# Last four c and u pairs of each layer as seven quarter products, with the gate run reordered

### Which function is being tuned?

```python
def rmsnorm(x, g): ...                       # x * rsqrt(mean(x*x) + eps) * g
def short_conv_mixer(cb, cc, cu, conv_w, w_out):
    z = cc * cu
    y = conv_w[2] * z + conv_w[1] * shift(z, 1) + conv_w[0] * shift(z, 2)   # causal, per feature
    return (cb * y) @ w_out
def hybrid_layer(x, ...):
    h = rmsnorm(x, norm_mix)
    cb, cc, cu, q, k, v, g, ga, gb = split(h @ w_in)
    y_conv = short_conv_mixer(cb, cc, cu, conv_w, w_conv_out)
    y_ret = retention_mixer(q, k, v, g, ...)
    merged = sigmoid(ga) * y_conv + sigmoid(gb) * y_ret
    x = x + merged @ w_o
    ...
```

### Which lines change?

Only c and u jobs 0 to 7 stay plain. Pairs 4 to 7 (c and u of one output tile) become the first four pairs of one quarter run of twelve: four of c and u, four of gb, four of b (gb now ahead of b). A c and u pair ends in `second_out * rstd_sq` and `first * that`, kept unconvolved in `Alf`. During the four gb pairs each of these tiles is convolved: ScalarE takes the first tap into `early`, VectorE adds two taps, ScalarE copies the result back. The four T sums and their parts are formed within four plain pairs instead of eight, with the scaling and the sigmoid warm-up at the first job. The multiplication of the convolved tile by `rstd` is taken out of the c and u stage; instead `Clf` (the gate ga) is multiplied by `rstd` in the MIX stage. The weights are laid out in the new order.

```diff
-JOB_B = JOB_CU + CU_JOBS
-JOB_GB = JOB_B + DT
-JOB_RET = JOB_GB + DT
+PLAIN_CU = DT // 2
+JOB_RUN = JOB_CU + 2 * PLAIN_CU
+JOB_GB = JOB_CU + CU_JOBS
+JOB_B = JOB_GB + DT
+JOB_RET = JOB_B + DT
+RUN_PAIRS = DT - PLAIN_CU + DT
+GB_STEP, B_STEP = DT - PLAIN_CU, DT - PLAIN_CU + DT // 2
...
-T_HIGH_STEPS = {6: T3, 7: T1, 8: T2, 10: T4}
+T_HIGH_STEPS = {2: T3, 3: T1, 4: T2, 5: T4}
...
@@ TensorE
-                jobs(n + JOB_CU, CU_JOBS, H_hi, H_lo, tiles + TILE_H)
+                jobs(n + JOB_CU, 2 * PLAIN_CU, H_hi, H_lo, tiles + TILE_H)
                 pe.wait_ge(t_ready, 4 * (2 * L + 1))
-                fast_run(n + JOB_B, DT)
+                fast_run(n + JOB_RUN, RUN_PAIRS)
...
@@ ScalarE
+            def first_tap(L, m):
+                at = PAR_CONV + L * PAR_LAYER + 2 * DT + m
+                act.wait_ge(bank_free, L * LAYER_JOBS + JOB_CU + 2 * m + RING + 2)
+                nc.scalar.activation(early[:, m % 2, :], Alf[:, m, :], ACT.Copy,
+                                     scale=par[:, at:at + 1]).then_inc(tap_ready, 1)
+            def keep_conv(L, m):
+                act.wait_ge(taps_added, L * (DT - PLAIN_CU) + m - PLAIN_CU + 1)
+                nc.scalar.activation(Alf[:, m, :], early[:, m % 2, :], ACT.Copy).then_inc(conv_kept, 1)
...
                     copy_first(n)
+                    if not bz and GB_STEP < j <= B_STEP:
+                        keep_conv(L, PLAIN_CU + j - 1 - GB_STEP)
                     piece_highs("S1", n)
                     if more:
                         piece_highs("A11", n + 2)
+                    if not bz and GB_STEP <= j < B_STEP:
+                        first_tap(L, PLAIN_CU + j - GB_STEP)
                     keep_third(n)
...
-                for a in range(CU_JOBS):
-                    if a + RING - 1 < CU_JOBS:
+                for a in range(2 * PLAIN_CU):
+                    if a + RING - 1 < 2 * PLAIN_CU:
                         ahead_at(n + JOB_CU + a + RING - 1)
...
-                    if a == 1:
+                    if a == 0:
                         scaled_halves(L, 0)
-                    if a == CU_JOBS - RING:
                         nc.scalar.activation(warm[:, :], ones[:, 0:1], ACT.Sigmoid)
...
@@ VectorE
+                def run_second(n):
                     j = STEP_OF[n]
+                    if j < GB_STEP:
+                        V.tensor_tensor(second_out[:, :], second_out[:, :], rstd_sq[:, :], ALU.mult).then_inc(bank_free, 1)
+                    elif j < B_STEP:
+                        gate_second(Af[:, 2 * (j - GB_STEP) + 1, :])
                     else:
+                        bz_second(2 * (j - B_STEP) + 1)
+                def run_first(n):
+                    j, src = STEP_OF[n], first_bank(n)
+                    if j < GB_STEP:
+                        V.tensor_tensor(halves(Alf[:, PLAIN_CU + j, :]), src, halves(second_out[:, :]),
+                                        ALU.mult).then_inc(bank_free, 1)
+                        fence()
...
+                def later_taps(j, part):
+                    if part or not GB_STEP <= j < B_STEP:
+                        return
...
+                    V.scalar_tensor_tensor(out=acc[:, 1:S], in0=zs[:, 0:S - 1], scalar=column(PAR_CONV + DT, L, m),
+                                           in1=acc[:, 1:S], op0=ALU.mult, op1=ALU.add)
+                    fence()
+                    V.scalar_tensor_tensor(out=acc[:, 2:S], in0=zs[:, 0:S - 2], scalar=column(PAR_CONV, L, m),
+                                           in1=acc[:, 2:S], op0=ALU.mult, op1=ALU.add).then_inc(taps_added, 1)
...
-                    else:
-                        V.tensor_tensor(Alf[:, m, :], Af[:, 4, :], rstd[:, :], ALU.mult)
...
@@ VectorE, c and u stage: the sums and low parts of T move forward
-                    if m in (1, 2, 3):
-                        t_sums(0, (T3, T2, T4)[m - 1])
-                    elif m == 4:
+                    if m == 0:
+                        t_sums(0, T3)
+                        t_sums(0, T2)
+                    elif m == 1:
+                        t_sums(0, T4)
                         t_lows(0, T3)
                         t_lows(0, T1)
-                    elif m == 5:
+                    elif m == 2:
+                        sum_low("S3", ahead)
                         t_lows(0, T2)
                         t_lows(0, T4)
...
-                mix_run(n + JOB_B, DT, b_and_gate_second, b_and_gate_first, last_convolved)
+                mix_run(n + JOB_RUN, RUN_PAIRS, run_second, run_first, later_taps)
...
@@ VectorE, MIX stage
                     dve.wait_ge(ev_ready, L * EV_LAYER + EV_MIX + 2 * (m // 2) + 2)
+                    V.tensor_tensor(Clf[:, m, :], Clf[:, m, :], rstd[:, :], ALU.mult)
+                    fence()
                     job_done(r + (JOB_MIX + m) // RING, m % RING)
```

More of the change, by code:

```diff
@@ L137 @@
 FF_RUNS = {ff_run(L, g): DT // 2 for L, g in FAST}
-MIX_RUNS = {L * LAYER_JOBS + first: pairs for L in range(DEPTH) for first, pairs in ((JOB_B, DT), (JOB_GA, DT // 2))}
+MIX_RUNS = {L * LAYER_JOBS + first: pairs for L in range(DEPTH) for first, pairs in ((JOB_RUN, RUN_PAIRS), (JOB_GA, DT // 2))}
 RUNS = {**FF_RUNS, **MIX_RUNS}
@@ L439, in build @@
         bz_high_ready = sem("bz_high_ready")
+        tap_ready = sem("tap_ready")
+        taps_added = sem("taps_added")
+        conv_kept = sem("conv_kept")
         conv_ready = sem("conv_ready")
@@ L1495, in bz_high, with mix_run @@
                 nc.scalar.activation(C_hi[:, m, :], Alf[:, m, :], ACT.Copy).then_inc(bz_high_ready, 1)
-            def mix_run(n0, pairs, gates_from, tiles, bz):
+            def first_tap(L, m):
[6 more added lines that the diff above has]
+                nc.scalar.activation(Alf[:, m, :], early[:, m % 2, :], ACT.Copy).then_inc(conv_kept, 1)
+            def mix_run(n0, pairs, gates, tiles, bz):
+                L = n0 // LAYER_JOBS
                 def gate(n, t):
-                    if STEP_OF[n] >= gates_from:
+                    if STEP_OF[n] in gates:
                         sigmoid(n, t, tiles)
@@ L1707, in _ @@
                 n = L * LAYER_JOBS
-                for a in range(CU_JOBS):
-                    if a + RING - 1 < CU_JOBS:
+                for a in range(2 * PLAIN_CU):
+                    if a + RING - 1 < 2 * PLAIN_CU:
                         ahead_at(n + JOB_CU + a + RING - 1)
                     else:
-                        first_pieces(n + JOB_B, a + RING - 1 - CU_JOBS)
-                    if a == 1:
+                        first_pieces(n + JOB_RUN, a + RING - 1 - 2 * PLAIN_CU)
+                    if a == 0:
                         scaled_halves(L, 0)
-                    if a == CU_JOBS - RING:
                         nc.scalar.activation(warm[:, :], ones[:, 0:1], ACT.Sigmoid)
@@ L1718, in _ @@
                         t_highs(L, 0, T_HIGH_STEPS[a])
-                mix_run(n + JOB_B, DT, DT // 2, Af, False)
+                mix_run(n + JOB_RUN, RUN_PAIRS, range(GB_STEP, B_STEP), Af, False)
                 for m in range(DT):
@@ L1724, in _ @@
                         first_pieces(n + JOB_GA, m + RING - 1 - DT)
-                mix_run(n + JOB_GA, DT // 2, 0, Clf, True)
+                mix_run(n + JOB_GA, DT // 2, range(DT // 2), Clf, True)
                 for m in range(DT):
@@ L2373, in gate_first @@
                     V.tensor_tensor(halves(dst), src, halves(rstd[:, :]), ALU.mult).then_inc(bank_free, 1)
-                def b_and_gate_second(n):
+                def run_second(n):
                     j = STEP_OF[n]
-                    if j < DT // 2:
-                        bz_second(2 * j + 1)
-                    else:
[L2381 to L2387, removed]
-                    else:
-                        gate_first(Af[:, 2 * j - DT, :], first_bank(n))
+                    if j < GB_STEP:
+                        V.tensor_tensor(second_out[:, :], second_out[:, :], rstd_sq[:, :], ALU.mult).then_inc(bank_free, 1)
+                    elif j < B_STEP:
+                        gate_second(Af[:, 2 * (j - GB_STEP) + 1, :])
+                    else:
+                        bz_second(2 * (j - B_STEP) + 1)
@@ new lines, in run_first @@
+                def run_first(n):
[4 more added lines that the diff above has]
+                        fence()
+                    elif j < B_STEP:
+                        gate_first(Af[:, 2 * (j - GB_STEP), :], src)
+                    else:
+                        m = 2 * (j - B_STEP)
+                        if m >= PLAIN_CU:
+                            dve.wait_ge(conv_kept, L * (DT - PLAIN_CU) + m - PLAIN_CU + 1)
+                        bz_first(m, src)
@@ new lines, in later_taps @@
+                def later_taps(j, part):
+                    if part or not GB_STEP <= j < B_STEP:
+                        return
+                    m = PLAIN_CU + j - GB_STEP
+                    acc, zs = early[:, m % 2, :], Alf[:, m, :]
```

(36 more changed lines are left out.)

### What did one profiled run look like?

The page is one execution under the profiler, slowest core; times in us unless marked ns, Lnnn a source line. Parts: engine busy times, 40 slices in busy tenths (PEclk is TensorE's granted clock), DMA queues, the critical chain, the costliest instruction groups (busy, mean ns, idle before and its releaser), DMA issues.

```text
span 2423.4 us, 36468 instructions
## 1 busy us (share of the span) xinstructions
PE 2409.6 (99%) x12952; PEld 2047.6 (84%) x12952; DVE 1524.5 (63%) x2172; ACT 1026.6 (42%) x1583; POOL 1406.9 (58%) x1690
## 2 busy tenths in 40 slices
PE   9999999999999999999999999999999999999999
PEld 7888999888998888889998889988777777888887
DVE  7897736568766768967365666648866665623333
ACT  5333445242453533334452424524577776322222
POOL 6556566656766755566666567567342335555554
PEclk9999999999999999999999999999999999999999
DMA  5223232342433432232423424343211212333332
GB/s 192 86 65 100 70 131 88 107 151 76 163 128 107 169 92 87 70 95 82 127 83 110 148 79 165 141 166 107 63 53 40 62 49 70 89 104 94 104 90 93
DMA packets 64943, 248.20 MB, mean 102 GB/s; under 512 B 7200, under 2 KB 9888, under 8 KB 63520
## 3 DMA queue, kind: packets, MB, share of 16 engines
q1 hardware_dynamic: 62496, 218.13, 28.8%
q10 hardware_dynamic: 2304, 28.17, 2.9%
HBM read 244.17 MB, written 2.10 MB: 102 GB/s over the span
## 4 chain that ended last, share of the span: by engine, by line
PE 89%; DVE 5%; ACT 2%; issue 1%; POOL 1%; DVEq 1%; DMA 1%; SPq 0%; ACTq 0%; POOLq 0%
PE ps L723 84%; PE ps L1112 1%; PE ps L1125 1%; DMA w_raw<-weights 1%; PE ps L1141 1%; DVE ps L2280 1%; PE ps L1080 1%; POOL set_lo L641 1%; POOL w_lo L620 1%; ACT set_hi L1432 1%; ACT prob L1813 1%; DVE set_lo L2287 0%; DVEq L2274 0%; PE ps L1146 0%; DVE set_lo_f L2280 0%
## 5 line engine op out<-in xcount | busy, mean ns | idle before, releaser
L620 POOL TENSOR_TENSOR w_lo<-w_raw,w_hi 128x256 fp32r<-128x256 f32 x1256 | 1048.5, 868 | 705.4 <-ACT w_hi L1365 478.6
L723 PE MATMUL ps<-H_hi,w_hi 128*128 128x512 f32 x1232 | 492.7, 400 | 0.4 <-DVE H_lo L2695 0.4
L723 PE MATMUL ps<-H_hi,w_lo 128*128 128x512 f32 x1232 | 480.4, 390 | 0.0
L723 PE MATMUL ps<-H_lo,w_hi 128*128 128x512 f32 x1232 | 479.9, 390 | 0.0
L1365 ACT ACTIVATE w_hi<-w_raw 128x1024 fp32r<-128x1024 f32 x235 | 246.5, 1054 | 355.7 <-PE ps L723 355.5
L641 POOL TENSOR_TENSOR set_lo<-w_raw,set_hi 128x256 fp32r<-128x256 f32 x264 | 224.0, 874 | 159.7 <-ACT set_hi L1432 159.7
L723 PE MATMUL ps<-A_lo,w_hi 128*128 128x512 f32 x744 | 289.8, 389 | 0.0
L723 PEld LDWEIGHTS ps<-H_hi,w_hi 128*128 128x128 f32 x1232 | 231.4, 188 | 54.3 <-issue 8.9
L723 PEld LDWEIGHTS ps<-H_lo,w_hi 128*128 128x128 f32 x1232 | 231.6, 188 | 50.0 <-issue 4.5
L723 PEld LDWEIGHTS ps<-H_hi,w_lo 128*128 128x128 f32 x1232 | 231.3, 188 | 48.8
L723 PE MATMUL ps<-A_hi,w_hi 128*128 128x512 f32 x688 | 268.6, 390 | 0.1
(11 more groups left out here) (350 smaller groups left out, 5091.3 us busy)
## 6 DMA issues: line engine op xcount, KB each, us to landing
w_raw<-weights SPq DMA_DIRECT2D x403, 512.0 KB, 3.6
mod_w<-mod_weights ACTq DMA_DIRECT2D x8, 3072.0 KB, 11.0
toeplitz<-biases SPq DMA_DIRECT2D x14, 128.0 KB, 2.2
out<-X SPq DMA_DIRECT2D x7, 256.0 KB, 2.0
X<-x SPq DMA_DIRECT2D x3, 512.0 KB, 7.8
decay_sb<-decay ACTq DMA_DIRECT2D x1, 1024.0 KB, 7.0
ctx_sb<-context ACTq DMA_DIRECT2D x1, 1024.0 KB, 13.9
X<-x SPq DMA_DIRECT2D x2, 256.0 KB, 4.1
```

Source lines behind the costliest of these rows:

```text
L620: last = nc.gpsimd.tensor_tensor(lo[:, c:c + LOW_COLS], w_raw[:, q, c:c + LOW_COLS], hi[:, c:c + LOW_COLS].bitcast(F32), ALU.subtract)
L723: mm = nc.tensor.matmul(dst, w[l], xs[r], start=start and a == 0, stop=stop and a == 2, skip_group_check=joined)
```

### What were the times without the change?

| | |
|---|---|
| median of 3 runs | 2425.4 us (2424.8 to 2426.05) |
| profiled execution, its own time | 2425.18 us |
| its span in the trace | 2423.4 us |
| busy: TensorE (PE) / VectorE (DVE) | 2409.6 us (99%) / 1524.5 us (63%) |
| busy: ScalarE (ACT) / GpSimd (POOL) | 1026.6 us (42%) / 1406.9 us (58%) |
| granted TensorE clock | 1.00 of full speed |

### Faster or slower?

Run time stayed within half a per cent, up by 0.15%.

The changed kernel takes 2429.03 us (median of 20 runs, 2427.44 to 2430.87) against 2425.53 us before (20 runs, 2424.74 to 2426.28): 3.5 us slower, ratio 1.0015, 95% interval 1.0008 to 1.0022. The profiled execution took 2428.59 us with a span of 2426.8 us, and the granted TensorE clock is 1.00, as before.

A forecast was written before the change was run, and what follows sets the result against it. TensorE was taken to bound the kernel where the change acts: 2425.4 - 5.4 + 3.4 + 1.6 = 2425.0 us, put at 2424.5 us for the convolution leaving the B pairs; range 2419.5 to 2429 us.

The forecast's parts named there:

- The gain of the exchange: On TensorE, eight pairs change from plain jobs (10.9 us) to quarters (10.2 us): 5.4 us gained, 0.22%.
- The taps: In gb steps, two more VectorE operations exceed the slack and delay S1: 0.3 to 0.6 us a step, 3.4 us lost.
- The start of the c and u stage: ScalarE's scaled halves and table load delay job 4's parts; TensorE waits about 0.8 us in each layer, 1.6 us lost.
- The T sums fit into the shorter stage: In the shortened c and u stage, the T sums were said to fit; no time was charged.
- worth a little: The B pairs lose the convolution that lay beside them: a small unnumbered gain, taking 2425.0 to 2424.5 us.
- Slower by a loop through GpSimd, the weights' DMA and S3: Late S1 closes a loop: tapped steps over 11.2 us, eight lose 8 us, 2429.5 us; slower by over 0.2%: chance 0.10.
- The multiplication by `rstd` in the MIX stage: In the MIX stage it stands ahead of the wait for the job and should cost nothing.

### Why was the prediction wrong?

The forecast was 2424.5 us, 0.9 us faster; the measured outcome is 2429.03 us, 3.5 us slower, and its main cause is the opening of the longer run on VectorE. The change put the whole convolution of the last plain tile ahead of the run's first S3 sum, where before it had been spread over the run's first four pairs. S3 came 5.7 us after the end of the plain jobs instead of 2.4 us, the copy of the second bank on ScalarE and the low part of S1 on VectorE stood behind it in program order, and TensorE waited. Putting this one convolution back beside the run's pairs gave 2425.2 us against 2429.03 us: 3.8 us, the whole measured loss. It is not the only cost: a gain of 6.5 us on TensorE stood against 9.8 us more of lost time between its matmuls.

- **The gain of the exchange** was put at 5.4 us, from quarter pairs of 10.2 us. In that figure, the mean of two pairs, is one wait of about 0.3 us. Free of waits a pair takes 84 x 0.12 = 10.08 us against 10.89 us, and eight pairs are worth 6.5 us. As a net gain 5.4 us was about right: with the last plain tile's convolution beside the run's pairs, taps of 8 columns and most of the low parts of T left out, the kernel took 2421.3 us, 4.4 us below the kernel before.
- **The taps** in the gb steps were put at 3.4 us. Cut to 8 columns they gave back 2.9 us (2426.17 us), 0.36 us a step against the 0.3 to 0.6 us forecast. The step holds in its size: of the 1.9 us that the taps take in a step, the slack there swallowed most. How the rest splits between the taps themselves and a later S1 was not measured. ScalarE's share of the taps costs nothing that shows: with it left out too the kernel took 2426.36 us.
- **The start of the c and u stage** was put at 1.6 us, for the table load ahead of job 4. TensorE did not wait. The load is there, 1.28 us, but VectorE reached the differences of T, for which ScalarE waits, 1.4 us earlier (178.98 instead of 180.41 us), because GpSimd was idle beside it (see the last part). ScalarE was through at 184.97 us instead of the forecast 186.4 us, and GpSimd's low part of job 4 ran from 186.09 us, early enough. The term was wrong by all of its size.
- **"The T sums fit into the shorter stage"** is a step that failed. Their VectorE work was never added up: each low part takes 1.68 us, and the last two ended 0.6 us after the plain jobs. With most of the low parts and part of one sum left out the kernel took 2427.24 us, 1.8 us less, though this difference alone is not clear of the spread between runs (2424.26 to 2428.82 us against 2427.44 to 2430.87).
- **The opening of the run** is the step that failed most: the prediction had no term for it. It looked at which operations were added, and took the last tile's convolution, which the diff moves from the run's pairs to before the run, as relief for those pairs ("worth a little"). The move cost 3.8 us.
- **Slower by a loop through GpSimd, the weights' DMA and S3** was named as the strongest way to the other side, with over 11.2 us for every tapped step. The tapped steps took 10.5 to 11.0 us. That its 2429.5 us lies 0.5 us from the measured time is chance: the taps cost 2.9 us, not 8. (Its time also stood above the range's own upper end of 2429 us.) The loop exists: before the fourth pair of layer 0 the chain of waits runs from GpSimd's low parts through a load of 4.56 us to a late S3. But it was not switched off by itself, and the wait there, 0.65 us, stayed when the convolution was moved, so its share of the time is open.
- **The multiplication by `rstd` in the MIX stage** was said to cost nothing. From the gate run to the end of layer 0's feed-forward part the two traces keep the same distance, 2.4 to 2.5 us, so it costs nothing that shows.

The three causes don't add up exactly: 2.9, 1.8 and 3.8 us alone, 7.7 us together. Of the 9.8 us by which TensorE's lost time grew, some 2 us are then left. Eight more quarter pairs at the 0.18 us that a pair lost before would be 1.5 us of it, an estimate. What putting gb ahead of b does by itself no run shows.

### What carries over to other kernels?

When a stage is shortened, add up the busy time that the helping engine has to do in it, operation by operation, and compare it with the new length; then ask when that engine reaches the first operation of the next stage. Work that stands between a stage's last result and the next stage's first input is paid for in large part by the engine that waits, while the same work placed beside steady pairs hides in their slack: here a convolution of 2.6 us cost 1.9 us more in each layer ahead of the run than beside its first pairs. An exchange is best priced by the pace free of waits, and the waits as terms of their own.

### What did the runs show of the hardware?

VectorE's operations with two inputs in SBUF took longer while GpSimd worked. The same instruction (the low part of a gated tile, 128x512) took 1.07 us in the kernel before, at 175.48, with GpSimd busy from 175.00 to 179.43, and 0.69 us in the changed kernel, where GpSimd was idle from 174.55 to 186.09:

```profile
175.48 1.07 DVE L1955 TENSOR_TENSOR C_lo<-C_lo_f,C_hi 128x512 fp32r<-128x512 f32 x1
```

```profile
175.67 0.69 DVE L1979 TENSOR_TENSOR C_lo<-C_lo_f,C_hi 128x512 fp32r<-128x512 f32 x1
```

The four operations from there on took 1.07, 1.22, 1.07 and 0.81 us before and 0.69, 0.74, 0.69 and 0.43 us in the changed kernel, 1.6 us less. The two products of the convolution that have two inputs in SBUF took 0.75 us each at 182.24 and 183.07 in the changed kernel, with GpSimd idle, and 1.07 us each at 192.06 and 193.21 with GpSimd busy. Operations of 128x512 with one input in PSUM stayed at 0.68 to 0.70 us with GpSimd idle (180.12 and 180.90) or busy (188.23 and 190.29). One input was not always enough: the convolution's first operation, which reads one tile in SBUF, took 0.49 us at 181.68 and 0.92 us at 191.07. The Trainium skill, page "SBUF — State Buffer", section "Who interferes with whom", says that a VectorE instruction with two SBUF inputs contends with a GpSimd instruction that reads SBUF, and one with at most one does not (outside the modes that use both ports). For two inputs the traces agree, 1.07 against 0.69 us; whether the one-input operation ran in a mode with both ports they don't show. It is why delaying GpSimd's work at the start of the c and u stage sped VectorE up, by 1.4 us at the differences of T, and why the same convolution is dearer where GpSimd forms low parts.

The copy of the second bank (219.17 us) stood on ScalarE behind the high part of S3 (218.67 us), which had waited 2.27 us for VectorE, though the last matmul of the copy's own input had started at 216.76 us. The Trainium skill, page "PSUM — Partial Sum Buffer", section "Engine vs sequencer instructions", calls the queues of ScalarE, VectorE and GpSimd strict FIFO. The trace agrees: an operation whose input was there did not pass the one ahead of it. With the sum late, this order (and that of VectorE, where the low part of S1 stood behind the same sum) cost 1.4 us of TensorE's time in each layer.
